# Group D of a hybrid encoder step: one run of 20 two-tile steps instead of four loops over a head pair

## The diff under test

Group D becomes a class of its own, Windows. There is no loop on the engines and no meeting of engines between pairs: the four pairs are one list of 20 steps. A pair has four steps of two tiles and one of the sample's tile. A step on TensorE is: scores of the next step, outputs of the step before, one whole result of the projection, transposes of this step, and behind a pair's last step a second result. The queries are read in m.o directly; m.q and its copy are gone. Maximum, sink, sum and reciprocal of a tile's two heads are done at once, on 128x2 in place of twice 128x1. The scores of a step's two tiles share a bank, and one signal follows both; the transposes of a tile's two heads share a bank and are copied with one instruction of 512 columns; the outputs of both tiles are copied with one of 256. Strips and sinks have two buffers, the negated sinks are computed once for a pair, and the strip of pair j is fetched once pair j - 2 is done with its buffer.

```diff
+class Windows:
...
+        in_pair = [(t, t + 1) for t in range(0, NQT - 1, 2)] + [(NQT - 1,)]
+        self.per = len(in_pair)
+        self.steps = [[(j, t) for t in tiles] for j in range(PAIRS) for tiles in in_pair]
...
+    def result(self, e, r):
+        self.tail.products(e, r // 6, 4 * (r % 6), 4 * (r % 6) + 4)
...
+    def tensor(self, e):
+        self.pe_scores(e, 0)
+        for n in range(len(self.steps)):
+            self.pe_scores(e, n + 1)
+            if n:
+                self.pe_out(e, n - 1)
+            first, end = self.first_result[n:n + 2]
+            self.result(e, first)
+            self.pe_turn(e, n)
+            if end - first == 2:
+                self.result(e, first + 1)
+        self.pe_out(e, len(self.steps) - 1)
...
+    def pe_scores(self, e, n):
+        if n >= len(self.steps):
+            return
+        m = self.m
+        if n >= 2:
+            e.wait_ge(self.front, self.upto(n - 2))
+        m.apart(e)
+        for j, t in self.steps[n]:
+            (a, b), (q0, nq) = self.keys(t), self.queries(t)
+            for h in range(2):
+                rows = slice(HEAD * h, HEAD * h + HEAD)
+                mm = e.matmul(self.bank((j, t), h)[0:nq, 0:b - a], m.o[rows, self.otile + j, q0:q0 + nq], m.kd[rows, a:b],
+                              start=True, stop=True, skip_group_check=True)
+        mm.then_inc(self.scores, 1)
...
+    def pe_turn(self, e, n):
+        m = self.m
+        for i, (j, t) in enumerate(self.steps[n]):
+            x, nq = (j, t), self.queries(t)[1]
+            e.wait_ge(self.scaled, self.order[x] + 1)
+            if n:
+                e.wait_ge(self.back, self.upto(n - 1))
+            m.apart(e)
+            for h in range(2):
+                for b, (_, kw) in enumerate(self.blocks(t)):
+                    at = self.place(t, h, b)
+                    mm = e.transpose(m.pst[i][0:kw, at:at + nq], self.wk(x, h)[0:nq, P * b:P * b + kw], m.ident[0:nq, 0:nq])
+            mm.then_inc(self.turned, 1)
...
+    def pe_out(self, e, n):
+        m = self.m
+        if n:
+            e.wait_ge(self.kept, n)
+        e.wait_ge(self.back, self.upto(n))
...
+    def scalar(self, e):
+        e.preload_act_table_set("natural_log_exp_and_others")
+        for x in self.steps[0]:
+            self.sc_weights(e, x)
+        for n, step in enumerate(self.steps):
+            following = self.steps[n + 1] if n + 1 < len(self.steps) else []
+            for x in following[0:1]:
+                self.sc_weights(e, x)
+            if n:
+                self.sc_output(e, n - 1)
+            for x in following[1:2]:
+                self.sc_weights(e, x)
+            for x in step:
+                self.sc_turned(e, x)
+        self.sc_output(e, len(self.steps) - 1)
...
+    def sc_weights(self, e, x):
+        m, (j, t) = self.m, x
+        (a, b), nq, s = self.keys(t), self.queries(t)[1], self.small(x)
+        e.wait_ge(self.front, self.order[x] + 1)
+        for h in range(2):
+            c = s.start + h
+            neg, wk = m.negmax[0:nq, c:c + 1], self.wk(x, h)[0:nq, 0:b - a]
+            e.activation(m.esink[0:nq, c:c + 1], m.sink[0:nq, 2 * (j % 2) + h:2 * (j % 2) + h + 1], ACT.Exp, bias=neg)
+            e.activation(wk, wk, ACT.Exp, bias=neg, accum_out=m.rowsum[0:nq, c:c + 1]).then_inc(self.probs, 1)
...
+    def vector(self, e):
+        self.ve_sinks(e, 0)
+        for x in self.steps[0]:
+            self.ve_front(e, x)
+        for n, step in enumerate(self.steps):
+            first, end = self.first_result[n:n + 2]
+            following = self.steps[n + 1] if n + 1 < len(self.steps) else []
+            if n and n % self.per == 0:
+                self.ve_leave(e, first - 1)
+            if following and following[0][1] == 0:
+                self.ve_sinks(e, following[0][0])
+            self.ve_scale(e, step[0])
+            for x in following[0:1]:
+                self.ve_front(e, x)
+            for x in step[1:2]:
+                self.ve_scale(e, x)
+            for x in following[1:2]:
+                self.ve_front(e, x)
+            self.ve_leave(e, first)
+        self.ve_leave(e, self.first_result[-1] - 1)
...
+    def ve_front(self, e, x):
+        m, (j, t) = self.m, x
+        (a, b), nq, s, n = self.keys(t), self.queries(t)[1], self.small(x), self.at[x][0]
...
+        e.wait_ge(self.scores, n + 1)
+        if n >= 2:
+            e.wait_ge(self.turned, self.upto(n - 2))
+        m.apart(e)
+        for h in range(2):
+            c = s.start + h
+            at = 256 * (j % 2) + s0
+            e.tensor_tensor_reduce(self.wk(x, h)[0:nq, 0:b - a], self.bank(x, h)[0:nq, 0:b - a], m.strip[0:nq, h, at:at + b - a],
+                                   1.0, -3e38, ALU.add, ALU.max, m.mx[0:nq, c:c + 1]).then_inc(self.biased, 1)
+        e.wait_ge(self.biased, 2 * self.order[x] + 2)
+        e.wait_ge(self.opposite, j + 1)
+        e.scalar_tensor_tensor(m.negmax[0:nq, s], m.mx[0:nq, s], -1.0, m.negsink[0:nq, 2 * (j % 2):2 * (j % 2) + 2],
+                               ALU.mult, ALU.min).then_inc(self.front, 1)
...
+    def ve_scale(self, e, x):
+        m, t = self.m, x[1]
+        (a, b), nq, s, i = self.keys(t), self.queries(t)[1], self.small(x), self.order[x]
+        total = m.rowsum[0:nq, s]
+        e.wait_ge(self.probs, 2 * i + 2)
+        e.tensor_tensor(total, total, m.esink[0:nq, s], ALU.add).then_inc(self.sums, 1)
+        e.wait_ge(self.sums, i + 1)
+        e.reciprocal(total, total).then_inc(self.inv, 1)
+        e.wait_ge(self.inv, i + 1)
+        for h in range(2):
+            wk = self.wk(x, h)[0:nq, 0:b - a]
+            ins = e.tensor_scalar(wk, wk, m.rowsum[0:nq, s.start + h:s.start + h + 1], None, ALU.mult)
+        ins.then_inc(self.scaled, 1)
...
+    def gpsimd(self, e):
+        for j in range(PAIRS):
+            if j >= 2:
+                last = self.order[(j - 2, NQT - 1)]
+                e.wait_ge(self.front, last + 1)
+                e.wait_ge(self.probs, 2 * last + 2)
+                self.m.apart(e)
+            self.load(e, j)
...
-            m.mx, m.negmax = sb(ctx, f"mx{layer}", [P, 4]), sb(ctx, f"negmax{layer}", [P, 4])
+            m.mx, m.negmax = sb(ctx, f"mx{layer}", [P, 8]), sb(ctx, f"negmax{layer}", [P, 8])
             m.rowsum, m.esink = sb(ctx, f"rowsum{layer}", [P, 8]), sb(ctx, f"esink{layer}", [P, 8])
-            m.sink = sb(ctx, f"sink{layer}", [P, 2])
+            m.sink = sb(ctx, f"sink{layer}", [P, 4])
...
             attention_scratch(ctx, 1, 4, 512)
-            m.q = sb(ctx, "q1", [P, T])
+            m.negsink = sb(ctx, "negsink1", [P, 4])
...
             c = Attend(nc, m, "C", 0, io, st, 0)
-            d = Attend(nc, m, "D", PAIRS, io)
-            out = d.tail = OutProject(nc, m, "out1", 84, 4, 16, filled=KT, per_pair=3 * KT // PAIRS)
+            out = OutProject(nc, m, "out1", 84, 4, 16, filled=KT, per_pair=3 * KT // PAIRS)
+            d = Windows(nc, m, PAIRS, io, out)
...
-                    d.load_strip(e, 0)
                     c.pairs(e, c.gpsimd, last=True)
-                    d.pairs(e, d.gpsimd)
-                    e.wait_ge(d.strip_in, 32 * (PAIRS + 1))
...
                     c.pairs(e, c.scalar, last=True)
-                    d.pairs(e, d.scalar)
+                    d.scalar(e)
...
                     c.wait_all(e)
-                    d.pairs(e, d.tensor)
+                    d.tensor(e)
                     d.wait_all(e)
                     out.tensor(e)
...
                     e.sem_inc(out.bank_free, 1)
-                    d.pairs(e, d.vector)
+                    d.vector(e)
                     out.vector(e)
```

79 lines of the change are left out of this document (added).

## What the kernel has to compute

```python
def softmax_attend(q, k, v, bias, mask, scale, sink=None):
    s = jnp.einsum('...qgrd,...kgd->...grqk', q, k, preferred_element_type=jnp.float32) * scale + bias
    s = jnp.where(mask, s, NEG_INF)
    if sink is not None:
        sk = jnp.broadcast_to(sink.astype(jnp.float32)[:, :, None, None], s.shape[:-1] + (1,))
        p = jax.nn.softmax(jnp.concatenate([s, sk], axis=-1), axis=-1)[..., :-1]
```

## The kernel as it stood

| what | value |
| --- | --- |
| median of 3 runs | 3142.59 us (3135.61 to 3146.33) |
| profiled execution, its own time | 3142.83 us |
| its span | 3140.5 us |
| PE busy | 2947.1 us (94%) |
| DVE busy | 1759.3 us (56%) |
| ACT busy | 871.3 us (28%) |
| group D, from the last output of C to the rest of the projection | 2069.28 to 2227.02 us |

### Its profile

One profiled execution on the slowest core, in us unless ns is written; L12 is line 12 of the kernel. 1 busy time (PEld: TensorE's weight loads), 2 busy tenths in 40 slices (PEclk: granted clock), 3 DMA queues, 4 the chain that ended last, 5 costly groups with the idle time before them and its releaser, 6 DMA issues. The chain is left out here.

```text
span 3140.5 us, 48800 instructions
## 1 busy us (share of the span) xinstructions
PE 2947.1 (94%) x17408; PEld 2581.3 (82%) x17408; DVE 1759.3 (56%) x3207; ACT 871.3 (28%) x2000; POOL 694.5 (22%) x396
## 2 busy tenths in 40 slices
PE   6999999998999999999989899888989999999997
PEld 4878777755999999999988755554579999999997
DVE  4444466653755556555555255666376555555556
ACT  3444444422211111111131144455241111111113
POOL 2111111101333223222331100000043232233323
PEclk8999999999999999999999999999999999999999
DMA  2111111001111111111011100000011111111111
GB/s 96 42 50 56 52 39 38 28 24 51 42 48 42 48 42 48 42 48 42 21 53 41 40 9 8 7 11 27 24 61 43 44 44 48 41 42 48 42 41 57
DMA packets 52847, 127.65 MB, mean 41 GB/s; under 512 B 11808, under 2 KB 20016, under 8 KB 52688
## 3 DMA queue, kind: packets, MB, share of 16 engines
q1 hardware_dynamic: 44208, 108.33, 10.7%
q0 software_dynamic: 5312, 16.80, 1.5%
q10 hardware_dynamic: 3168, 0.18, 0.1%
HBM read 111.52 MB, written 13.76 MB: 40 GB/s over the span
## 5 line engine op out<-in xcount | busy, mean ns | idle before, releaser
L1518 PE MATMUL ps<-hh,wh 128*128 128x384 f32 (+1 forms) x2096 | 689.9, 329 | 15.3 <-DVE hl L183 9.1
L1518 PE MATMUL ps<-hl,wh 128*128 128x384 f32 (+1 forms) x2096 | 688.8, 329 | 0.0
L1518 PE MATMUL ps<-hh,wl 128*128 128x384 f32 (+1 forms) x2096 | 688.2, 328 | 0.0
L1688 POOL TENSOR_TENSOR wl<-raw,wh 128x1024 fp32r<-128x1024 f32 x132 | 382.0, 2894 | 1014.3 <-ACT wh L1620 1014.3
L1518 PEld LDWEIGHTS ps<-hh,wh 128*128 128x128 f32 x2096 | 395.2, 189 | 19.7 <-DVE hl L183 10.9
L1518 PEld LDWEIGHTS ps<-hh,wl 128*128 128x128 f32 x2096 | 395.6, 189 | 0.0
L1518 PEld LDWEIGHTS ps<-hl,wh 128*128 128x128 f32 x2096 | 394.0, 188 | 0.4
L1620 ACT ACTIVATE wh<-raw 128x1024 fp32r<-128x1024 f32 x132 | 138.6, 1050 | 428.6 <-PE pot L1552 295.8
L1630 ACT ACTIVATE tail<-u 128x2 f32<-128x2 f32 x88 | 17.9, 203 | 713.3 <-DVE u L1744 713.3
L1762 DVE SCALAR_TENSOR_TENSOR gates<-u,par,gates 128x1090 f32<-128x1090 f32 x88 | 203.9, 2317 | 3.1
L430 PE MATMUL pot<-hh_mix,wh_mix 128*128 128x384 f32 (+1 forms) x504 | 182.5, 362 | 4.4 <-DVE k_next L468 2.5
(11 more groups left out here) (344 smaller groups left out, 5966.2 us busy)
## 6 DMA issues: line engine op xcount, KB each, us to landing
raw<-in_ffn_w SPq DMA_DIRECT2D x132, 512.0 KB, 3.2
w<-in_w SPq DMA_DIRECT2D x64, 256.0 KB, 2.6
raw_mix<-in_w SPq DMA_DIRECT2D x12, 512.0 KB, 3.5
w<-in_w_out SPq DMA_DIRECT2D x16, 256.0 KB, 2.7
strip<-in_bias POOLq DMA_DIRECT2D x5, 640.0 KB, 4.4
x<-in_x SPq DMA_DIRECT2D x4, 768.0 KB, 9.0
out_y<-x SPq DMA_DIRECT2D x4, 768.0 KB, 4.4
out_bv<-vt POOLq DMA_DIRECT2D x4, 512.0 KB, 3.9
```

Of the source, the lines that this page charges most:

```text
L1518: mm = e.matmul(bank[:, 0:b - a], w[:, n % 3, k * P:(k + 1) * P], x[:, k, a:b], start=k == 0 and first, stop=k == KT - 1 and w is m.wl)
L1688: e.tensor_tensor(m.wl[:, n % 3, :], m.raw[:, n % 3, :], m.wh[:, n % 3, :].bitcast(F32), ALU.subtract).then_inc(self.low, 1)
```

## Forecast, written ahead of the run

TensorE was taken to bound group D, with losses at the seams and a low clock behind them. Work 116.4, waits 6.2, fill 3.7 and end 0.7 make 127.0 us for 157.74; 3143 - 30 = 3113, range 3102 to 3130.

## On the chip

Faster: a run takes 0.79% less time than it did.

After: 3116.26 us (median of 5 runs, 3111.30 to 3119.67), beside 3141.83 for the kernel before (3135.61 to 3146.33) on the same chip; ratio 0.9921, 95% interval 0.9909 to 0.9933, so 25.6 us (0.8%) faster. Predicted: 3113, range 3102 to 3130. The profiled execution took 3116.26 with a span of 3114.7.

The account below looks back on a forecast made before the run.

Parts of the forecast that it names:

- The sum for D: Group D of layer 1: work, waits, fill and end make 127.0 us in place of 157.74, gain rounded to 30.
- TensorE's work: TensorE in D: scores, outputs, results and transposes counted start to start, 29.1 us a pair, 116.4 for four.
- waits, fill and end: TensorE's losses in D: 6.2 us of waits over four pairs, 3.7 at the start, 0.7 at the end.
- The operations on 128x2: VectorE's small operations for two heads: not in the trace, priced as 128x1 ones, 0.15 to 0.21 us.
- The fill: Start of D: 10.7 us until the first output matmuls, 7.0 of work, 3.7 lost; slack covers a clock fall.
- The wait before the second result of a single step: TensorE in a pair's single step: waits about 0.6 us for VectorE to give back the one result bank.
- only then may the output matmuls of step n start: Two-tile steps: a chain through VectorE and ScalarE of 6.13 us must end first, giving waits of 0.1 to 0.3.
- the rule on PSUM banks: Two tiles share a score bank; separate banks would cut the chain to 5.5 us and save 2.8 in all.
- The signs: If right: D about 127 us, no 0.50 clock after 10 us, two-tile steps 5.8 to 6.0, TensorE over 93% busy.
- Rival 1: D: only the seams go, steady pace stays; D 140.3 us, 17 less, total 3126; chance 0.15.
- Rival 3: TensorE in D: short groups with small waits drop it to 1.2 GHz; D 155.2 us, total 3152; chance 0.05.
- The step that failed: D's end is on the path, so a microsecond less in its 157.74 us is one less for the program.

Follow-up runs that it names:

- the last experiment: Against the kernel after with 40 one-instruction signals: each step's output matmuls stand behind the projection's result instead of ahead of it; 3100.98 us, ratio 0.9883.
- one-tile kernel with pieces: Kernel after with D as 36 one-tile steps, projection results in pieces of one or two matmuls around each tile's transposes; 3122.40 us, ratio 0.9942.
- one-tile kernel with whole results: Kernel after with D as 36 one-tile steps, a whole projection result in two of three steps; 3151.14 us, ratio 1.0035.
- runs with signals: One-instruction TensorE signals to nobody added behind the output projection: kernel after with 40, 3107.05 us; with 8, 3125.92; kernel before with 100, 3154.55.
- 40 signals: Kernel after with 40 one-instruction TensorE signals added between the output projection and the last feed-forward stage; 3107.05 us, ratio 0.9888.
- five kernels compared above: Kernel before, kernel after, after with 40 and with 8 added TensorE signals, before with 100; four feed-forward rounds took 586.32, 594.65, 589.56, 602.07 and 590.61 us.
- 8 signals: Kernel after with 8 one-instruction TensorE signals added behind the output projection; 3125.92 us, ratio 0.9948.
- 100 of them: Kernel before with 100 one-instruction TensorE signals added behind the output projection; 3154.55 us, ratio 1.0037.

## Review

### Why the prediction was right, and where it wasn't

**The sum for D.** Forecast 127.0, measured 124.74. By terms: TensorE's work 116.4, measured 114.65 busy; waits, fill and end 6.2 + 3.7 + 0.7 = 10.6, measured 10.4 by the six lines of waits. The term that was too large is the work, by 1.75 us of the 2.3. The operations on 128x2, priced by those on 128x1, took what was taken for them. The fill was sized at 3.7 lost of 10.7; measured 9.36 - 6.48 = 2.9 lost of 9.36.

**The waits.** The total held; their places didn't. I spread 0.1 to 0.3 over every two-tile step; measured are 0.37 and 0.83 in two of four and none in the others, 5.2 us in D where the sum has 4 x 0.7 = 2.8. The large one stands behind the scores that hold the short sample tile: they take 0.54 us in place of 1.13, and so cover less of the copies. The wait before the second result of a single step was foretold as 0.6 and is 0.4. The place was named rightly, "only then may the output matmuls of step n start", and the last experiment shows that it was a matter of order alone. So the rule on PSUM banks that I weighed (the Trainium skill, "PSUM — Partial Sum Buffer", section "PSUM bank collisions raise a hardware error") was not what kept these waits: they went with the tiles still sharing a bank. Whether scores in banks of their own would help wasn't tried.

**The signs.** D near 127 us, a clock that stays up, and a second result that waits came as named. Two signs didn't: the steps take 5.3 to 6.0 us by the transposes, not 5.8 to 6.0, and TensorE is busy 114.65 of 124.74 us, 92%, not over 93. The last was never in the sum, which has 116.4 of 127.0, 92% too.

**Which part does it.** The sum counted groups from start to start and so got the total right without saying what each part is worth. The prediction's opening names two losses, the seams and the low clock behind them; the handovers between small groups, which the sum does count, are the third. In the chain of kernels from before to after the parts are 13.2 for two-tile steps with meetings and old low clock, 2.9 for small operations, 7.6 for query copies and 9.3 for seams, 33.0 together; another order of undoing could share them out otherwise. Rival 1 (only the seams go, D 140.3, 17 us less) is nearest to the one-tile kernel with pieces: 138.60, 19.1 less. It sized its own part fairly (36 tiles at 11.32 / 3 are 135.8 there, not 135.9); it failed where it took the steady pace as fixed since "TensorE is 94% busy there". That busy share held the handovers of small groups.

**The clock.** "The clock may well fall here as it does now" (the fill) was wrong: 1.00 from the start on. With the query copy put back it falls there, so the copy is the cause for that place. At the seams it isn't alone: copies and seams in two-tile steps leave the clock at 1.00 with waits of 1.5 us, and in the kernel before, with 2.0 and the meeting of the engines, it fell. Rival 3 (TensorE drops to 1.2 GHz within D) did not come in this kernel, where no wait in a step behind the fill exceeds 0.83 us. It is real in the one-tile kernel with whole results: 13 waits of 1.7 us on average for the copies, a mean clock of 0.91, 0.56 in the stretch shown, and D longer than before. There the rule from the Trainium skill, "TensorE: Matmul & The Clock Gate", section "A second HAM failure mode: psum-queue depth-cycling", agrees with a trace: the granted clock goes down and up again several times in D. For the change itself it didn't decide. The size of one wait doesn't tell: 1.4 us in the fill and 1.5 at a seam left the clock at 1.00.

**The step that failed** is the first one: "a microsecond less in these 157.74 us is a microsecond less for the program". D gave 33.0, the feed-forward loop took 594.65 - 586.32 = 8.3 back, 24.7 in sum, beside 25.6 between the medians. Straight code in place of four passes of a loop moved the top of a later loop in TensorE's program, by the runs with signals to a place where each jump back waits twice. The end of D is on the path, as the prediction says; that the code behind D keeps its time was assumed without a reason. So the total came within 3.3 us of the forecast partly by luck: D gave 3.0 us more than the rounded 30, the loop took 8.3, and the remaining 2.0 lie in the medians (the kernel before at 3141.83, not 3143) and outside these stretches.

**Open**: what sets the grid of blocks in the kernel before, why some jumps cost nothing at all, what hides 40 signals, what two-tile steps are worth without whole results, and whether the engines' meeting, beside the copy, made the clock fall at the old seams.

### What to carry to other kernels

Count TensorE's groups from start to start, not by their busy time: here small groups in turn cost a tenth of D in handovers that the views count as busy. When code grows or shrinks ahead of a loop on TensorE, look at the first matmuls behind each jump back before and after; if a second wait "issue" has come in, empty instructions ahead of the loop can take it out. Their number has to be tried: here 40 did, and 8 made it worse. And where an engine waits ahead of short work, put its longest work there: the same instructions, with the result of the projection between the copies and their users, took 7 us less, with ScalarE's copies of the outputs moved to match.

### What was not expected of the hardware

A jump back on TensorE makes it wait 0 to 1.8 us in these traces, and in three of the five kernels compared above it waits a second time, 0.4 to 2.3 us, 4 to 12 matmuls behind the jump's target. With 8 signals the two waits also brought the granted clock to 0.51 for 3.4 us in every round. Over four rounds all this costs 4.1 to 19.9 us, for the same loop. A signal on TensorE isn't free either: 100 of them ahead of a stage put its start off by 9.3 us, while 40 put off nothing.
